# Expert rows found a step earlier, and three small reorderings on TensorE, in a two-layer decoder trunk

### What is the reference?

```python
mem_n = rmsnorm(mem, mem_g)
# layer 0
x = x + pool_moba_mixer(rmsnorm(x, g), w_in, pool_w, pool_scale, w_out, cos, sin)   # 12 heads, causal
x = x + memory_cross_attention(rmsnorm(x, g), mem_n, wq, wkv, wo)                   # 4 heads, 256 keys
x = x + swiglu(rmsnorm(x, g), wg, wu, wd)                                           # 2816 wide
# layer 1: compressed, selected and window branches of 16 heads, gated
x = x + nsa_mixer(rmsnorm(x, g), w_in, pe_k, pe_v, k_w1, k_w2, v_w1, v_w2, w_out, cos, sin)
x = x + memory_cross_attention(rmsnorm(x, g), mem_n, wq, wkv, wo)
x = x + moe_swiglu(rmsnorm(x, g), router_w, wg, wu, wd)
return rmsnorm(x, final_g)

def compress_blocks(t, pe, w1, w2):      # once for keys, once for values
    return gelu(flat_blocks(t + pe) @ w1) @ w2

def moe_swiglu(h, router_w, wg, wu, wd): # top 2 of 8 experts, 3584 wide
    for e in range(8):
        out = out + gate[..., e:e + 1] * swiglu(h, wg[e], wu[e], wd[e])
```

### What does the change do?

In each expert, `choose` and `find_rows` move from step `LAST` - 1 to `LAST` - 2, and the copy of the row numbers from step `LAST` to `LAST` - 1. In the first expert, the turn of the first step's activations moves behind the first quarter of the second step's gate products. Five of the 16 products of the first half of the value compression move ahead of the waits before the first sparse scores. In the first layer's cross-attention three zero products into bank 3 are issued before the wait for the heads. The last probability turn of the block attention and of the sparse attention goes to bank 0, without a wait for an emptied bank. The calls that pass `last=True` on ScalarE are left out below.

```diff
 def turn(blocks, full, done, b, width=P, rows_=P):
-    bank_free(full, done)
+    if b in (4, 5):
+        bank_free(full, done)
...
 def turn_probs(a, buf, is_causal, between=None, only=None, last=False):
...
-        if by_dve(is_causal, tt, kc):
+        if last and tt == kc == 1:
+            turn(blocks, act_turn_full, act_turn_done, 0)
+        elif by_dve(is_causal, tt, kc):
             dve_turn(blocks)
...
 def turn_y(tt):
+    if layer == tt == 0:
+        keep_going(3, 3)
     pe.wait_ge(heads_ready, t.next(heads_ready))
...
-turn_probs(2, probs[0], True)
+turn_probs(2, probs[0], True, last=True)
...
-def hidden(v, hh):
-    if hh == 0:
+def hidden(v, hh, js=range(16)):
+    if hh == js[0] == 0:
         hidden.w = ring[...]
-    for j in range(16):
+    for j in js:
...
 nsa_turn_q(0)
 nsa_turn_k(0)
+hidden(1, 0, range(0, 5))
 pe.wait_ge(act_turn_done, t.value(act_turn_full))
 pe.wait_ge(dve_turn_done, t.value(dve_turn_full))
 nsa_scores(0)
 nsa_turn_q(1)
-hidden(1, 0)
+hidden(1, 0, range(5, 16))
...
-def e_wide(bnk, fresh=False):
+def e_wide(bnk, fresh=False, behind_first=None):
     for q in range(PARTS):
+        if q == 1 and behind_first is not None:
+            behind_first()
...
+def first_turn():
+    pe.wait_ge(totals_taken, 1)
+    e_turn()
...
-e_wide(4, first_ and s == 0)
+e_wide(4, first_ and s == 0, first_turn if first_ and s == 1 else None)
...
-if s == 0 and first_:
-    pe.wait_ge(totals_taken, 1)
-e_turn()
+if s or not first_:
+    e_turn()
...
-if s == LAST - 1 and not last_:
+if s == LAST - 2 and not last_:
     find_rows()
...
 # VectorE
+if s == LAST - 2 and not last_:
+    choose(it + 1)
 if s == LAST - 1 and not last_:
-    choose(it + 1)
-if s == LAST and not last_:
     ve.wait_ge(row_of_full, t.next(row_of_full))
     ve.tensor_copy(row_of[:, :], ps[:, 7, S:S + 1]).then_inc(row_of_ready, 1)
```

More of the change, by code:

```diff
@@ L898, in _, with turn_probs @@
             scores.k = 0
-            def turn_probs(a, buf, is_causal, between=None, only=None):
+            def turn_probs(a, buf, is_causal, between=None, only=None, last=False):
                 for tt, kc in blocks_of(is_causal)[slice(0, None) if only is None else only]:
@@ L1247, in nsa_probs_turn @@
             def nsa_probs_turn(a, only=None):
-                turn_probs(nsa + a, nsa_probs[a % 2], True, only=only)
+                turn_probs(nsa + a, nsa_probs[a % 2], True, only=only, last=a == 7)
             def nsa_y(m):
@@ L1501, in step, with turned_block @@
                 sc_.wait_ge(act_step, t.next(act_step))
-            def turned_block(dst, n=512, rows_=P, scale=1.0):
+            def turned_block(dst, n=512, rows_=P, scale=1.0, bank=4):
                 sc_.wait_ge(act_turn_full, t.next(act_turn_full))
-                sc_.activation(dst, ps[0:rows_, 4, 0:n], ACT.Copy, scale=scale).then_inc(act_turn_done, 1)
+                sc_.activation(dst, ps[0:rows_, bank, 0:n], ACT.Copy, scale=scale).then_inc(act_turn_done, 1)
             def arrived(slot, loads=1):
@@ L1583, in exps, with turn_probs @@
                     ins.then_inc(probs_ready, 1)
-            def turn_probs(to, is_causal):
+            def turn_probs(to, is_causal, last=False):
                 for k, (tt, kc) in enumerate(blocks_of(is_causal)):
@@ L1590, in turn_probs @@
                     elif not by_dve(is_causal, tt, kc):
-                        turned_block(to[:, slot_of(is_causal, k), :])
+                        turned_block(to[:, slot_of(is_causal, k), :], bank=0 if last and tt == kc == 1 else 4)
             def y_high(ks):
@@ L1717, in _ @@
             high(7, 0)
-            turn_probs(pT, True)
+            turn_probs(pT, True, last=True)
             y_high(slice(4, 6))
```

### What did one profiled run look like?

How to read it: one execution, slowest core, us unless ns; L and a number is a source line. 1 busy time by engine, 2 the same in 40 slices (tenths; PEclk the granted TensorE clock), 3 DMA queues, 4 the chain that set the end, 5 groups by cost and what they waited for, 6 DMA issues and landing times.

```text
span 1540.4 us, 21339 instructions
## 1 busy us (share of the span) xinstructions
PE 1512.7 (98%) x7528; PEld 1246.1 (81%) x7528; DVE 1231.1 (80%) x1366; ACT 1082.8 (70%) x1327; POOL 63.4 (4%) x78
## 2 busy tenths in 40 slices
PE   9999999999999999999999999999999999999997
PEld 6878788887888877888888888888888888888886
DVE  5556655546457669999999999999999999999997
ACT  5655644445354568778878888888888888888886
POOL 5000000000000000000000000000000000000130
PEclk9999999999999999999999999999999999999999
DMA  9901645686430439999999999999999999999980
GB/s 344 319 0 55 219 164 180 203 300 222 164 110 1 174 128 355 393 389 382 378 379 361 389 381 375 382 379 374 383 374 369 388 377 363 389 369 380 391 344 28
DMA packets 203418, 448.96 MB, mean 291 GB/s; under 512 B 6346, under 2 KB 37156, under 8 KB 203300
## 3 DMA queue, kind: packets, MB, share of 16 engines
q1 hardware_dynamic: 199648, 431.93, 76.8%
q0 software_dynamic: 3280, 15.73, 2.6%
q10 hardware_dynamic: 436, 0.57, 0.1%
HBM read 442.45 MB, written 9.96 MB: 294 GB/s over the span
## 4 chain that ended last, share of the span: by engine, by line
PE 91%; DVE 3%; DMA 3%; ACT 2%; issue 1%; POOL 0%; POOLq 0%; ACTq 0%; DVEq 0%
PE ps L1392 18%; PE ps L1387 18%; PE ps L1389 18%; PE ps L753 8%; PE ps L756 8%; PE ps L761 8%; DMA h<-token_rows,row_of 3%; PE ps L928 2%; PE ps L1415 1%; PE ps L890 1%; PE ps L862 1%; PE ps L1175 1%; PE ps L723 1%; PE ps L936 1%; PE ps L1369 0%
## 5 line engine op out<-in xcount | busy, mean ns | idle before, releaser
L2592 DVE TENSOR_TENSOR w_lo<-ring,w_hi 128x1024 fp32r<-128x1024 f32 x672 | 810.5, 1224 | 57.2 <-ACT w_hi L1896 18.1
L1896 ACT ACTIVATE w_hi<-ring 128x1024 fp32r<-128x1024 f32 x672 | 711.7, 1061 | 176.3 <-PE ps L1392 176.3
L1387 PE MATMUL ps<-w_hi,x_hi 128*128 128x512 f32 x896 | 354.0, 395 | 0.0
L1389 PE MATMUL ps<-w_hi,x_lo 128*128 128x512 f32 x896 | 349.0, 390 | 0.0
L1392 PE MATMUL ps<-w_lo,x_hi 128*128 128x512 f32 x896 | 276.6, 390 | 1.0 <-DVE w_lo L2592 0.9
L1997 DVE TENSOR_TENSOR f_w_lo<-ring,f_w_hi 128x1024 fp32r<-128x1024 f32 (+1 forms) x139 | 169.0, 1223 | 116.4 <-ACT f_w_hi L1520 116.0
L1520 ACT ACTIVATE f_w_hi<-ring 128x1024 fp32r<-128x1024 f32 (+1 forms) x139 | 145.2, 1053 | 117.7 <-PE ps L761 117.5
L1392 PEld LDWEIGHTS ps<-w_lo,x_hi 128*128 128x128 f32 x896 | 167.9, 188 | 37.7 <-DVE w_lo L2592 2.3
L1389 PEld LDWEIGHTS ps<-w_hi,x_lo 128*128 128x128 f32 x896 | 168.5, 188 | 33.2
L1387 PEld LDWEIGHTS ps<-w_hi,x_hi 128*128 128x128 f32 x896 | 168.3, 188 | 33.3
L753 PE MATMUL ps<-f_w_hi,hT_hi 128*128 128x512 f32 (+2 forms) x448 | 172.8, 388 | 1.4 <-DVE hT_lo L2007 1.4
(11 more groups left out here) (315 smaller groups left out, 1248.4 us busy)
## 6 DMA issues: line engine op xcount, KB each, us to landing
ring<-in_moe_w_gate SPq DMA_DIRECT2D x56, 2048.0 KB, 9.7
ring<-in_moe_w_up SPq DMA_DIRECT2D x56, 2048.0 KB, 10.3
ring<-in_moe_w_down SPq DMA_DIRECT2D x56, 2048.0 KB, 9.6
ring<-in_ffn_w_gate SPq DMA_DIRECT2D x11, 1024.0 KB, 5.5
ring<-in_ffn_w_up SPq DMA_DIRECT2D x11, 1024.0 KB, 8.0
ring<-in_ffn_w_down SPq DMA_DIRECT2D x11, 1024.0 KB, 5.2
ring<-in_w_in_ab SPq DMA_DIRECT2D x4, 2048.0 KB, 13.2
ring<-in_w_in_c SPq DMA_DIRECT2D x4, 2048.0 KB, 13.8
```

What stands on the lines that cost most here:

```text
L1387: pe.matmul(ps[:, bnk, :], hi, w_h, start=first_ and (bnk != part.open), stop=False, skip_group_check=True)
L1389: pe.matmul(ps[:, bnk, :], lo, w_h, start=False, stop=False, skip_group_check=True)
L1896: sc_.activation(w_hi[:, high_e.k % STAGES, :], raw(slot, q), ACT.Copy).then_inc(hi_ready, 1)
L2592: ve.tensor_tensor(w_lo[:, st, :], raw(slot, q), w_hi[:, st, :].bitcast(F32), ALU.subtract).then_inc(lo_ready, 1)
```

### How long did it take before?

| | us |
|---|---|
| median of 3 runs | 1544.02 (1541.2 to 1545.48) |
| profiled execution, its own time | 1542.42 |
| its span | 1540.4 |
| TensorE busy | 1512.7 (98%) |
| VectorE busy | 1231.1 (80%) |
| ScalarE busy | 1082.8 (70%) |
| mean granted TensorE clock | 0.998 |

### What happened to the run time?

About level: a run takes 0.37% less time than it did.

| | us | ratio to the kernel before |
|---|---|---|
| before, median of 14 runs | 1544.02 (1541.2 to 1546.76) | |
| changed, median of 14 runs | 1537.78 (1536.51 to 1539.79) | 0.9963 [0.9955, 0.9971] |
| changed, profiled execution / its span | 1539.79 / 1537.8 | |

The kernel is 6.2 us (0.37%) faster. The profiled execution after is the slowest of its 14 runs and the one before (1542.42 us) is among the faster of its own, so the two traces differ by 2.6 us of span only. Where that comes from can be read stage by stage. All ratios here leave out slow runs, of which there was one, of the change without the rows (2174.57 us, at a mean granted clock of 0.651).

A forecast was written before the change was run, and what follows sets the result against it. TensorE, busy for 98% of the span, was taken to bound the kernel. The terms 3.5 + 1.4 + 0.6 + 0.3 - 0.4 gave 5.4 us less (0.35%): 1538.6 us, between 1535.5 and 1542.5.

The forecast's parts named there:

- the earlier gather of the expert rows: Expert stage, seven later experts: rows asked for one step (about 17 us) earlier have landed when wanted; minus 3.5 us.
- The three zero products: First cross-attention, wait of 0.87 us for the heads: they cost nothing and probably keep the clock; minus 1.4 us, weighed.
- The five compression products: Ahead of the first sparse scores: five products, 0.12 us apart, fill 0.6 of the 0.90 us wait; minus 0.6 us.
- Bank 0 for the last probability turn: Frees 0.3 us in block attention; in sparse attention VectorE's turn ends the next wait anyway.
- The moved turn of the first expert: Behind the next step's first quarter: wins nothing, as transposes follow the wait for VectorE instead of filling it; plus 0.4 us.
- its worst case: 2 us unbroken idleness before that quarter's low products drops the clock, zero products save nothing, other waits return: 1546 us; slower 0.04.

### Why the time fell, and where the prediction held and where it did not

**The main cause is the earlier gather of the expert rows.** The forecast was 1538.6 us (1535.5 to 1542.5), and 1537.78 were measured. TensorE is busy for 98% of the span, and in the expert stage its only wait that comes again from expert to expert was for the gathered token rows: the gather lands 8 us after it is asked for, and it was asked for 7.7 to 7.8 us before its rows were wanted. Asked for a step earlier, it lands in time, and product and row transpose follow each other in 0.46 us at all seven places. The forecast put this at 3.5 us. With the rows alone the kernel took 1539.12 us against 1542.6 (0.9979 [0.9971, 0.9988], minus 3.5 us), and the traces before and after the whole change differ by 3.9 us at those places: 3.5 us of late starts, and 0.4 us as the eight transposes of each expert take 0.79 instead of 0.85 us. With the whole change except the rows, the ratio was 0.9994 [0.9983, 1.0005]. Two traces in which the clock stayed full at every place named here, of the whole change and of the whole change except the rows, have spans of 1534.7 and 1539.6 us; the late starts (4.5 us) and the slower transposes (0.4 us) of the second make up the 4.9 us between them.

**The three zero products** ahead of the cross-attention's wait for the heads were put at 1.4 us, a chance-weighted share of the 1.7 us of lost full-speed work. The traces fit their mechanism: they fit in the wait of 0.87 us, and the clock stayed full behind it in all five traces that have them, while it fell in two of the three without. The third, of the rows alone, kept its clock without them, so eight traces do not show that it is they that keep it. The size in the trace was off: the output product ended 0.9 us earlier, not 1.7. At full speed it runs into waits of 0.18 and 0.23 us for VectorE that the slow clock had hidden, which is half of what is missing; the other half is not explained. In medians their worth is not settled: left out of the whole change, the time rose to 1540.97 us (0.9984) on the chip where the whole change with only the moved turn undone took 1536.65 us (0.9966); added to the rows they gave 0.9977, against 0.9979 for the rows alone on another chip.

**The five compression products** moved ahead of the first sparse scores were put at 0.6 us and brought 1.0 in the trace. The step that failed is the pitch: I took 0.12 us from the count of records, but each product has two (five products appear as x10), so the pitch is 0.228 us (64 records in 7.30 us). Five of them take 1.14 us, and fill all of the 0.90 us of the wait.

**Bank 0 for the last probability turn** was put at 0.3 us in the block attention and brought nothing. The step that failed is the next wait: the wait of 0.34 us for ScalarE went, and a wait of 0.44 us for VectorE's turn appeared right behind it (119.87). I had seen this for the sparse attention and not for the block attention, where VectorE's end was hidden under the earlier wait. Neither bank 0 nor the compression products had a run of their own; their worth is read from the traces alone.

**The moved turn of the first expert**, now behind the first quarter of the next step, was put at plus 0.4 us. With the clock full, it costs 0.35: from the low product to the next quarter it is 0.58 us with the turn put back (584.46 to 585.04) and 0.93 us with the turn moved (584.06 to 584.99). VectorE makes the low part at the same moment either way. But the forecast's main sum left out what its worst case named: the wait is now 2.2 us in one piece, and in the trace after the clock fell behind it to 0.75 and 0.82, which makes it 2.2 us in all. In another execution of the same program it did not fall. In all, it fell there in two of the four traces with the turn moved and in none of the four without. The six runs with the turn put back had none above 1537.7 us; of the 14 of the change seven were at 1538.6 to 1539.8, and these have a mean granted clock of 0.996 or 0.997 where the other seven have 0.998. So a lower clock goes with the longer times. That it is this fall is not shown: only one of the seven has a trace, in which the clock fell at the launch too, and with only the rows and the zero products, the turn left in its place, four of nine runs lay at 1540.0 to 1540.3 us.

**What stays open** is the rest of the 6.2 us. On another chip the whole change gave 0.9979 [0.9969, 0.9989], 3.6 us, instead of 0.9963 [0.9955, 0.9971], and there the rows with the zero products alone were as fast. So about 3.5 us (1.9 to 4.5 by the interval) are shown to come from the rows; the other parts add between nothing and 2.7 us. How often the clock falls is the likely reason for that spread, and not shown. That 6.2 us came so near the forecast 5.4 is in part luck: the terms beside the rows missed in both directions.

### What carries over to other kernels?

Count a prefetch from when its data is wanted back to when its request can be made, with the latency that the trace shows under the stage's own traffic, and give it one step more than it needs: a wait of half a microsecond per round is easily missed beside 98% busy. A reordering that removes one wait wins only if no other engine's result holds up the next instruction just as long; look behind each wait for the second one. And work moved out of an idle stretch makes a longer one, behind which the clock can fall.

### What did the runs show of the hardware that was not expected?

The granted clock fell or stayed from one execution to the next of one program: 0.88 or 1.00 between 6 and 20 us, 0.75 or 1.00 behind the same wait of 2.2 us. It also stayed at 1.00 behind the 0.87 us wait in the cross-attention when only the rows were moved, where the kernel before fell to 0.50, its lower level of 1.2 GHz. The Trainium skill, "TensorE: Matmul & The Clock Gate", section "What's actually happening", says that the monitor behind the clock is not tied to the kernel's start and that the point of change varies by run; the 0.88 and 1.00 over the same stretch behind the launch are in line with that. One execution can thus carry some 3 us that another has not (spans of 1537.8 and 1534.7 us), and a change of 0.2% has to be judged on many runs and not on two traces.
